# The order of VectorE's free work in a hybrid conv, pool and SwiGLU block on eight cores

## The diff under test

Pool steps are put at chosen steps of chosen units (`POOL_STEPS`) and no longer spread evenly from step 0 over two or three groups. Conv taps get a list of their own and go to steps 2 and 3 of the unit behind, where they stood at steps 0 and 1; in those units step 1 takes nothing. In the first `dn` group of a chunk one weight sum each goes to steps 3 and 6 and none to steps 0 and 1 (there were three); the chunk's second group takes the other three (one at step 0, two at step 1).

```diff
+POOL_STEPS = {7: (0, 0, 0, 1, 0, 0, 1), 8: (0, 0, 0, 1, 1, 0, 1), 9: (0, 0, 0, 0, 1, 0, 0),
+              11: (0, 0, 0, 1, 0, 1, 1), 12: (0, 0, 0, 1, 1, 1, 1), 13: (0, 0, 0, 0, 1, 0, 0),
+              15: (0, 0, 0, 1, 0, 1, 1), 16: (0, 0, 0, 1, 1, 1, 1), 17: (0, 0, 0, 0, 0, 1, 0),
+              18: (0, 0, 0, 0, 0, 1, 0), 19: (0, 0, 0, 0, 0, 1, 0)}
...
-    line = [("h", 4), ("cv", 3, 1), ("cv", 3, 2)]
+    line, taps, slow = [("h", 4)], [("cv", 3, 1), ("cv", 3, 2)], []
...
+        if p[0] == "cv":
+            taps += [("cv", p[1], 1), ("cv", p[1], 2)]
+        if p[0] == "vb":
+            for q in range(2):
+                slow += [("pt", 2 * p[1] + q, k) for k in range(p[1] + 2)]
...
-                if p[0] == "cv":
-                    line[:0] = [("cv", p[1], 1), ("cv", p[1], 2)]
-                if p[0] == "vb":
-                    for q in range(2):
-                        slow += [("pt", 2 * p[1] + q, k) for k in range(p[1] + 2)]
-                    slow_left = 3 if p[1] < 3 else 2
...
-                steps.append(take((1, 1 if g == ng - 1 else 2)[s] if s < 2 else len(line) if g == ng - 1 else 0))
+                if u[2] == 0 and g == 0:
+                    k = (0, 0, 0, 1, 0, 0, 1)[s]
+                elif u[2] == 0:
+                    k = (1, 2, 0, 0, 0, 0, len(line))[s]
+                else:
+                    k = (1, 1 if g == ng - 1 else 2, 0, 0, 0, 0, len(line) if g == ng - 1 else 0)[s]
+                steps.append(take(k))
+            elif n in (6, 9, 10, 13, 14):
+                got = take(share(len(line), 7 - s)) if s != 1 else []
+                if s in (2, 3) and taps:
+                    got = [taps.pop(0)] + got
+                steps.append(got)
             else:
-                steps.append(take(share(len(line), 7 - s + 7 * (ng - 1 - g))))
-            k = share(len(slow), max(1, 7 * slow_left - s))
+                steps.append(take(share(len(line), 7 - s)))
+            k = POOL_STEPS.get(n, (0,) * 7)[s]
```

More of the change, by code:

```diff
@@ L194, in share @@
     return -(-left // places)
+POOL_STEPS = {7: (0, 0, 0, 1, 0, 0, 1), 8: (0, 0, 0, 1, 1, 0, 1), 9: (0, 0, 0, 0, 1, 0, 0),
[3 rows of a table added]
 def sum_plan():
-    sums, tails, after_dn0 = {}, {}, {}
-    line = [("h", 4), ("cv", 3, 1), ("cv", 3, 2)]
-    slow, slow_left = [], 0
-    ready = set(STRASSEN)
+    sums, tails = {}, {}
+    line, taps, slow = [("h", 4)], [("cv", 3, 1), ("cv", 3, 2)], []
     def take(k):
@@ L212, in sum_plan @@
         ng = len(groups_of(n))
-        if g == 0 and n + 1 in ready and n + 1 != N_FF0 + NPL:
+        if g == 0 and n + 1 in STRASSEN and n + 1 != N_FF0 + NPL:
             line += [("w", n + 1, i) for i in range(5)]
@@ L216, in sum_plan @@
         prev = BEFORE[n, g]
-        for s in range(7):
-            if s == 0 and prev is not None:
-                p = UNITS[prev[0]]
-                if p[0] == "cv":
-                    line[:0] = [("cv", p[1], 1), ("cv", p[1], 2)]
-                if p[0] == "vb":
-                    for q in range(2):
-                        slow += [("pt", 2 * p[1] + q, k) for k in range(p[1] + 2)]
-                    slow_left = 3 if p[1] < 3 else 2
-                if p[0] == "ff" and p[1] != LAST_C and not (p[1] == 1 and p[2] == 0):
-                    pair = PAIR0[p[1]] + p[2] // 2
-                    line += [("a", pair, i) for i in ((0, 1, 3, 4) if p[2] % 2 else (2,))]
+        p = UNITS[prev[0]] if prev is not None else ("none",)
+        if p[0] == "cv":
[3 more added lines that the diff above has]
+                slow += [("pt", 2 * p[1] + q, k) for k in range(p[1] + 2)]
+        if p[0] == "ff" and p[1] != LAST_C and not (p[1] == 1 and p[2] == 0):
+            pair = PAIR0[p[1]] + p[2] // 2
+            line += [("a", pair, i) for i in ((0, 1, 3, 4) if p[2] % 2 else (2,))]
+        for s in range(7):
             if u[0] == "gate" and s == 5 and u[1] > 0:
@@ L231, in sum_plan @@
             if u[0] == "dn":
-                steps.append(take((1, 1 if g == ng - 1 else 2)[s] if s < 2 else len(line) if g == ng - 1 else 0))
-            else:
-                steps.append(take(share(len(line), 7 - s + 7 * (ng - 1 - g))))
-            k = share(len(slow), max(1, 7 * slow_left - s))
+                if u[2] == 0 and g == 0:
[10 more added lines that the diff above has]
+                steps.append(got)
+            else:
+                steps.append(take(share(len(line), 7 - s)))
+            k = POOL_STEPS.get(n, (0,) * 7)[s]
             tsteps.append(slow[:k])
             slow = slow[k:]
-        slow_left -= 1
         sums[n, g], tails[n, g] = steps, tsteps
```

## The computation

```python
h = rmsnorm(x, norm1_g)
b_a, c_a, v_a, v_b, g_a, g_b = jnp.split(h @ w_in, splits, axis=-1)
u = causal_depthwise_conv(c_a * v_a, conv_w, conv_b)      # 3 taps
y_a = (b_a * u) @ w_a_out
p = multiscale_pool(v_b)           # trailing means over 2, 4, 8, 16 frames, less the frame
y_b = einsum("bsgc,gcd->bsgd", p, w_pool).reshape(B, S, D_MODEL) * pool_scale
merged = sigmoid(g_a + gb[:D]) * y_a + sigmoid(g_b + gb[D:]) * y_b
x = x + merged @ w_o
x = x + swiglu(rmsnorm(x, norm2_g), w_ffn_gate, w_ffn_up, w_ffn_down)
return rmsnorm(x, final_g)
```

## The kernel as it stood

| | before |
|---|---|
| time, median of 3 runs | 1478.04 us (1476.84 to 1478.70) |
| the profiled execution: time, span of its slowest core | 1478.63 us, 1477.1 us |
| TensorE busy | 1423.4 us (96%), 6727 matmuls |
| VectorE busy | 1058.4 us (72%) |
| ScalarE, GpSimd busy | 307.0 us, 308.6 us |
| idle of TensorE before matmuls of line 479 | 24.9 us, of it 12.6 us released by line 1065 |
| mean granted TensorE clock, core by core | 0.988 to 0.992 |

### Its profile

The page is one execution under the profiler, slowest core; times in us unless marked ns, Lnnn a source line. Parts: engine busy times, 40 slices in busy tenths (PEclk is TensorE's granted clock), DMA queues, the critical chain, the costliest instruction groups (busy, mean ns, idle before and its releaser), DMA issues.

```text
span 1477.1 us, 22003 instructions; the slowest of 8 cores (1472.8 to 1477.1 us)
## 1 busy us (share of the span) xinstructions
PE 1423.4 (96%) x6727; PEld 646.7 (44%) x6862; DVE 1058.4 (72%) x1642; ACT 307.0 (21%) x506; POOL 308.6 (21%) x319
## 2 busy tenths in 40 slices
PE   8999999899999999999999999999999999999993
PEld 3444444344444444444444444444444444444441
DVE  4877888766667778665767886788668866886444
ACT  3611111222211123330011111111111111111143
POOL 0200000000000036620000440044004400440075
PEclk9999999999999999999999999999999999999996
DMA  9834335454454486544344444444444444444425
GB/s 230 175 61 83 58 65 100 82 85 77 84 93 86 75 226 145 93 79 79 72 89 90 82 89 89 90 81 88 90 91 81 88 89 91 81 86 91 85 54 205
DMA packets 26175, 143.18 MB, mean 97 GB/s; under 512 B 3024, under 2 KB 3280, under 8 KB 11472
## 3 DMA queue, kind: packets, MB, share of 16 engines
q0 software_dynamic: 17568, 116.40, 44.1%
q1 hardware_dynamic: 8496, 25.37, 5.2%
HBM read 249.77 MB, written 8.39 MB: 175 GB/s over the span
## 4 chain that ended last, share of the span: by engine, by line
PE 89%; DVE 4%; issue 2%; DMA 2%; ACT 1%; POOL 0%; DVEq 0%; POOLq 0%; SPq 0%; ACTq 0%
PE ps L479 88%; DMA arena<-x_t 2%; DVE arena L871 1%; PE ps L501 1%; DVE arena L927 1%; DVE arena L1134 1%; ACT arena L1396 0%; DVE arena L1065 0%; DVE arena L822 0%; ACT arena L1583 0%; POOL arena L1736 0%; DVE arena L1089 0%; DVE arena L1013 0%; ACT arena L1563 0%; DVE arena L932 0%
## 5 line engine op out<-in xcount | busy, mean ns | idle before, releaser
L479 PE MATMUL ps<-arena 128*128 128x512 bf16 x6250 | 1381.3, 380 | 24.9 <-DVE arena L1065 12.6
L479 PEld LDWEIGHTS ps<-arena 128*128 128x128 bf16 x6384 | 622.5, 98 | 782.1 <-issue 46.8
L871 DVE TENSOR_TENSOR arena<-arena 128x1024 bf16<-128x1024 bf16 x450 | 321.9, 747 | 4.2 <-DMA arena<-wpack 4.2
L1656 POOL DMA_DIRECT2D arena<-wpack x105 | 57.1, 543 | 798.6 <-PE ps L479 778.9
L1089 DVE TENSOR_TENSOR arena<-arena,ps 128x512 f32<-128x512 f32 x106 | 72.8, 687 | 101.5 <-PE ps L479 101.4
L1464 ACT COPY arena<-ps 128x512 f32<-128x512 f32 x106 | 61.7, 582 | 262.4 <-PE ps L479 239.9
L1013 DVE TENSOR_TENSOR arena<-ps,arena 128x512 f32<-128x512 f32 x95 | 65.3, 687 | 48.4 <-PE ps L479 48.4
L1065 DVE TENSOR_TENSOR arena<-ps,arena 128x512 f32<-128x512 f32 x106 | 72.7, 686 | 36.6 <-PE ps L479 31.2
L983 DVE TENSOR_TENSOR arena<-ps,arena 128x512 f32<-128x512 f32 x96 | 65.1, 686 | 36.1 <-PE ps L479 30.5
L1110 DVE TENSOR_TENSOR arena<-ps,arena 128x512 f32<-128x512 f32 x95 | 65.2, 687 | 33.7 <-PE ps L479 33.7
L1071 DVE TENSOR_TENSOR arena<-ps,arena 128x512 f32<-128x512 f32 x106 | 73.0, 689 | 19.3 <-PE ps L479 16.1
(11 more groups left out here) (105 smaller groups left out, 646.5 us busy)
## 6 DMA issues: line engine op xcount, KB each, us to landing
arena<-wpack POOLq DMA_DIRECT2D x106, 1024.0 KB, 9.1
arena<-x_t SPq DMA_DIRECT2D x8, 1024.0 KB, 15.0
arena<-x_t SPq DMA_DIRECT2D x16, 512.0 KB, 16.7
out<-arena SPq DMA_DIRECT2D x32, 256.0 KB, 2.9
arena<-wpack POOLq DMA_DIRECT2D x16, 320.0 KB, 4.1
arena<-x_t SPq DMA_DIRECT2D x1, 128.0 KB, 2.5
prm<-sparams SPq DMA_DIRECT2D x1, 64.0 KB, 2.8
pos_sb<-pos SPq DMA_DIRECT2D x1, 8.0 KB, 11.6
```

The costliest lines, as they stand in the source:

```text
L479: ins = pe.matmul(out, lhs(k), rhs(k), start=(k == first), stop=(k == last), skip_group_check=True)
L871: v.tensor_tensor(out=weight(n, name), in0=q[a], in1=q[c], op=op).then_inc(VD.h, VD.up("w", n, i))
L1656: g.dma_start(out=ba(RAW[wslot(n)], sz), in_=wpack[:, off:off + sz]).then_inc(LW[wslot(n)].h, LW[wslot(n)].up(n))
```

## Forecast, written ahead of the run

The prediction took TensorE to bound the kernel, VectorE's order costing time only where a product waits for it. Gains of 6.5 + 2.4 + 3.5 = 12.4 us, less 1.9 us, gave 10.5 us: 1467.5 us, range 1463 to 1474 us.

## On the chip

Run time went down by 0.64%.

The changed kernel takes 1468.61 us (median; 1468.43 to 1470.0), the kernel before 1478.2 us beside it. The ratio is 0.9936 with a 95% interval from 0.9925 to 0.9948: faster by 9.6 us, or 0.64%.

The account below looks back on a forecast made before the run.

Parts of the forecast that it names:

- Waits of the projection stretch: First projections: TensorE waits three times, 7.5 us in all, for VectorE's subtraction; 6.5 us of it counted to go.
- The clock: First projections: TensorE's mean granted clock of 0.91 and 0.89 costs 3.45 us; 2.4 us of it counted as gain.
- New short waits in the fuller units: Conv and gate groups made fuller by the change: new short waits, some 1.9 us taken off the gain.
- The down groups: Feed-forward stage: without three weight sums ahead of the first subtraction 4.7 us go, perhaps 0.3 us per chunk back: net 3.5 us.
- the projection terms: First projections: 6.5 us of waits and 2.4 us of clock, less 1.9 us of new short waits.
- the down term: Feed-forward stage, down groups of each chunk: net gain of 3.5 us from moving the weight sums.

## Looking back

### Why the prediction was right, and where one step of it was wrong

The main cause: the kernel became faster since the pool steps, which had been crowded into one or two units of work after each block of pooled values (six in one unit, seven and one, seven and three), are spread over three to five units, so that VectorE no longer falls behind TensorE; a smaller part, 2.3 us on one core, comes from the conv taps' place behind the subtraction. With pool steps and conv taps changed alone the kernel took 0.9924 (0.9904 to 0.9944) of the time before, the whole gain; with the down groups changed alone 1.0003 (0.9994 to 1.0013).

Point by point:

- *Waits of the projection stretch.* 6.5 of 7.5 us were forecast to go. All went: two waits of 2.35 and 3.44 us behind crowded pool steps and one of 1.68 us behind conv taps. On core 0 the way from the first changed unit to the second norm came out 11.3 us shorter, as a mean over the eight cores 10.2 us.
- *The clock.* 2.4 of 3.45 us were forecast. On core 0, on which the sum was drawn up, the mean granted clock rose from 0.91 and 0.89 to 1.00 in the windows of 20 and 15 us around the two longer waits, so all 3.45 us came (by estimate 0.09 of 20 us and 0.11 of 15 us). Waits and clock make 10.95 of the 11.3 us. The clock term is not one of every core: on cores 3 and 5 the clock had stayed at 1.00 around the 2.35 us wait, and there the eight units from the first changed one on had taken 106.14 us, where the other six cores took 107.66 to 107.84 us.
- *New short waits in the fuller units*, 1.9 us, were forecast and none came. VectorE went from 145.85 to 150.90 us busy in the 180 us from 120 us on, and after the change no wait of TensorE is in them.
- *The down groups* are the step that failed. The prediction had the three weight sums ahead of a chunk's first subtraction as the loss: "Without them the subtraction ends ahead of its product, and the 4.7 us go," with 0.3 us per chunk given back, net 3.5 us. The four waits of 1.17 us did go, but four of 0.63 us in the second group and three of 1.01 us in the third took their place, 5.6 us for 4.7 us, and every core lost 0.8 us over the stage. The prediction counted one sum more for the second subtraction, at 0.3 us. But VectorE's work from the first subtraction to the second grew by all three, from two sums to five, and took 7.32 us where it had taken 5.64, while TensorE needs 6.20 us per group; TensorE waits 0.63 us. And the prediction did not follow the activation sum that moved to the second group's last step: it stood on VectorE's full chain to the third group, beside a GpSimd add, and took 1.06 us where it had taken 0.42 us. With that sum alone put back, the three 1.01 us waits vanished.
- *The total*, 1467.5 us forecast and 1468.61 us measured, is right partly by luck: on core 0 the projection terms were 4.3 us too small (7.0 us net of new waits against 11.3 us), the down term 4.3 us too large (3.5 us against a loss of 0.8 us). The slowest core after the change was also another one, 2.4 us behind the core on which the sum was drawn up.
- *Which half of the change in the projection mattered.* The change both spreads the pool steps and puts them behind the subtraction. Spread but first in each unit, they gave the same stretch without a wait (0.9935 of the time before, 0.9914 to 0.9957). Crowded but late, they gave waits of 2.17, 3.07 and 3.78 us and 1.0022 of the time before (1.0009 to 1.0035). Spreading is what pays; the late place is not. For the conv taps the place does pay, 2.3 us, most of it in the first unit done with seven products: with the taps early again a wait of 1.68 us came back there.

What stays open is whether the down order pays where the clock falls more easily. On another chip, with the old down groups, four cores took 147.95 to 149.15 us per chunk, partly at a lower granted clock (0.94 over 30 us on core 0), and the other four 146.92 or 146.93 us with the same waits of 1.16 us. In two kernels with the new groups on that chip the same four cores took 147.37 to 148.61 us and the other four 147.37 to 147.39 us. Each is one profiled execution, so what set the clock there is not shown.

### What to carry to other kernels

Where a second engine does free work between the steps that a busy TensorE needs, count its work against TensorE's time unit by unit, not over the whole stage: here six or seven pool steps in one unit made a product of the next unit wait 2.2 to 3.8 us in five of six places, though the stage had room. Spread first; the order inside a unit mattered here only where the units stayed crowded, and for the conv taps. When work is moved off one wait in a chain that is full, count the work from one deadline to the next, and follow every moved piece there, the small one included: here a sum of 0.42 us took 1.06 us in its new place and made a wait of 1.01 us.

### What the runs showed of the hardware

TensorE's granted clock fell behind some of its stalls, and the same stall did not do the same on every core. Of its two levels, 1.2 and 2.4 GHz, a mean of 1.00 shows only the higher, a lower mean both. In the kernel before, the 20 us around a wait of 1.68 us show 1.00 on all eight cores. The 20 us around a wait of 2.35 us show 0.91 on six cores and 1.00 on two. The 15 us around a wait of 3.44 us show 0.89 on all eight. With the pool steps late but crowded, the windows around waits of 2.17, 3.07 and 3.78 us show 0.93 (25 us), 0.83 (10 us) and 0.82 (20 us) on core 0, but around the first of them four of the eight cores show 1.00. A wait of 2.07 us in the gate units left 1.00 behind it on all eight cores before; after the change three cores show 0.89 over 15 us. Where the clock fell behind the 2.35 us wait, the eight units from the first changed one on, with the same waits, took 107.66 to 107.84 us, where it did not, 106.14 us: a fall cost about 1.6 us there. On core 0 of the kernel before, the two falls cost 3.45 us on top of 5.8 us of waits.

VectorE's bf16 sum of two tensors in SBUF took 0.42 us in the kernel before and 1.06 us where it started 0.49 us into a GpSimd add of 1.27 us that reads SBUF; it ended 0.28 us after that add. The Trainium skill, SBUF — State Buffer, in the section "Who interferes with whom", says that a VectorE instruction with two SBUF inputs contends with a GpSimd instruction that reads SBUF, and that the later of the two is blocked rather than slowed. The trace agrees: a full block until the add's end at 823.09 us and 0.42 us of work would end at 823.51 us, and the sum ended at 823.37 us, 0.14 us sooner. With the sum put ahead of the group's GpSimd adds it took 0.41 us. The subtractions and adds with one input in PSUM took 0.68 us beside the same GpSimd adds, as they did elsewhere.
